# Two gathering stages joined into one, with the second layer's attention and routing cut into pieces behind them

## What was changed

`fox` and the two calls of `peer` (and `store`) become one function, `trunk`. GpSimd issues 512 pairs in one loop: group 0 and group 1 of layer 0, then group 0 and group 1 of layer 1. What layer 1 needs of a group ahead of its gathering (residual, norms, projections of k, q, v and gate, attention, output projection, query projection, key scores, routing) is a generator, `chain(g)`, on each engine. `Behind` runs the next piece of it after a given position of the gathering: `chain(0)` behind the pairs of layer 0's group 1, `chain(1)` behind those of layer 1's group 0. On VectorE a piece comes 14 positions later in its own loop than on TensorE, on ScalarE 5. The projections are plain float32 for 128 tokens at a time. The weights come as blocks of 2 MB (1024 x 512) through two buffers instead of three; 4 blocks come ahead of the first gather, 12 (adaLN vectors) behind the first group, and 14 in each of the two chains. `mlstm` and `adaln_vectors` are as they were. `EVERY = 0` leaves the branches with `on_dve` unused.

```diff
+    def part(self, eng, u, out, xT, first, count):
+
+        b, _ = self.units[u]
+        w = self.slots[b % self.n_slots]
+        if first == 0:
+            eng.wait_ge(self.loaded[b % self.n_slots], 16 * (b // self.n_slots + 1))
+        for c in range(first, first + count):
+            mm = eng.matmul(out[:, :], xT[:, c * P:(c + 1) * P], w[:, c, :], start=(c == 0), stop=(c == DC - 1))
+        if first + count == DC:
+            mm.then_inc(self.done, 1)
...
-def fox(nc, chip, a):
...
+class Behind:
+    def __init__(self, pieces, shift):
+        self.pieces, self.shift = pieces, shift
+        self.at = next(pieces) + shift
+
+    def upto(self, at):
+        while self.at is not None and self.at <= at:
+            tile = next(self.pieces, "end")
+            self.at = None if tile == "end" else at + 1 if tile is None else tile + self.shift
...
+def trunk(nc, chip, a, out):
+    LAYERS = 2
+    GROUPS = LAYERS * G
+    N = GROUPS * SEL
+    BLOCKS = GROUPS * PAIRS
+    ACT_SHIFT, DVE_SHIFT, POOL_SHIFT = 5, 14, 14 + U_SLOTS
...
+        blocks = [(a["peer_wq"][0], n * WCOLS, WCOLS, True) for n in range(4)]
+        blocks += [(a["kv_ada_w"], n * WCOLS, WCOLS, VECTOR) for n in range(4)]
+        blocks += [(a["ada_w"][1], G1 * D + n * WCOLS, WCOLS, VECTOR) for n in range(8)]
+        for _ in range(G):
+            blocks += [(w, n * WCOLS, WCOLS, GROUP) for w, first in ((wk, 0), (wq, 0), (wk, 2), (wq, 2), (wo, 0))
+                       for n in range(first, first + 2)]
+            blocks += [(a["peer_wq"][1], n * WCOLS, WCOLS, GROUP) for n in range(4)]
+        pj = Project(ph, blocks, slots=2)
+        VEC, VECTORS = PR_H, 12
...
+        ROW_AT, VEC_AT, VEC_EVERY = 8, 16, 8
+        VEC_END = VEC_AT + VEC_EVERY * (VECTORS - 1) + VEC_EVERY // 2
+        START = [SEL * (g + 1) for g in range(G)]
+        BATCHES = [2, 4]
+        END = [39, 46]
+        WQ_EVERY = 3
...
+            behind = Behind(roots(), POOL_SHIFT)
             for n in range(N + LAG):
                 if n < N:
                     if n % PER == 0:
                         eng.wait_ge(idx_done, n // PER + 1)
                     if n >= U_SLOTS:
                         eng.wait_ge(dot_done, n - U_SLOTS + 1)
+                    behind.upto(n)
                     gather(u_rows, n, ub[n % U_SLOTS], u_in[n % U_SLOTS])
                 if n >= LAG:
                     m = n - LAG
-                    if m >= V_SLOTS:
-                        eng.wait_ge(summed, m - V_SLOTS + 1)
+                    if m >= V_SLOTS and on_dve(m - V_SLOTS):
+                        eng.wait_ge(added, dve_before[m - V_SLOTS] + 1)
+                    elif m >= V_SLOTS:
+                        eng.wait_ge(summed, pe_before[m - V_SLOTS] + 1)
...
+                def project(u, out, xT):
+                    pj.part(eng, unit(g, u), out, xT, 0, DC // 2)
+                    yield None
+                    pj.part(eng, unit(g, u), out, xT, DC // 2, DC // 2)
+                eng.wait_ge(xq_done, 2 * g + 2)
+                yield from project(U_K, bank[4], B)
+                yield s + 10
+                yield from project(U_K + 1, bank[5], B)
+
+                yield s + 12
+                eng.wait_ge(F_done, g + 1)
+                eng.transpose(bank[7][:, 0:FX_H], Fr[:, g * P:(g + 1) * P], chip.ident[0:FX_H, 0:FX_H]
+                              ).then_inc(fcol_ps, 1)
+                eng.wait_ge(f_read, g + 1)
+                yield from project(U_Q, bank[6], C)
+                yield s + 14
+                eng.wait_ge(fcol_done, g + 1)
+                yield from project(U_Q + 1, bank[7], C)
+
+                yield s + 16
+                eng.wait_ge(hn_done, 2 * g + 1)
+                turn(pair[2], Dw).then_inc(h_turned, 1)
+                yield s + 18
+                eng.wait_ge(hT_done, 2 * g + 1)
+                yield from project(U_V, bank[4], B)
+                yield s + 20
...
+                yield s + 24
+                eng.wait_ge(v_done, g + 1)
+                eng.wait_ge(hT_done, 2 * g + 2)
+                eng.wait_ge(const_done, 1)
+                score(0)
+                yield from project(U_O, bank[6], C)
+                yield s + 26
+                yield from project(U_O + 1, bank[7], C)
+                yield s + 28
+                turn_weights(0)
+                yield s + 30
+                attend(0)
+                yield s + 31
+                eng.wait_ge(so_done, g + 1)
+                score(1)
...
+                yield e
+                eng.wait_ge(y_done, before[g] + BATCHES[g])
+                turn(pair[2], Dw).then_inc(y_turned, 1)
+                yield e + 2
+                eng.wait_ge(yT_done, g + 1)
+                yield from project(U_OUT, bank[6], B)
+                yield e + 4
+                yield from project(U_OUT + 1, bank[7], B)
+
+                yield e + 11
+                eng.wait_ge(xs_done, 2 * g + 2)
+                turn(pair[2], A).then_inc(x_turned, 1)
...
+                yield e + 13
+                eng.wait_ge(xn_done, 2 * g + 2)
+                turn(pair[2], C).then_inc(tok_turned, 1)
+                yield from query(0)
+                for j in range(1, 5):
+                    at = e + 13 + WQ_EVERY * j
+                    yield at
+                    turn_query(j - 1)
+                    if j < 4:
+                        yield from query(j)
+                    yield at + 2
+                    score_keys(j - 1)
...
+            behind = Behind(everything(), 0)
             for n in range(N):
-                g, k = divmod(n, SEL)
-                eng.wait_ge(v_in[n % V_SLOTS], 16 * (n // V_SLOTS + 1))
-                eng.wait_ge(diag_done, n + 1)
-                for half in range(2):
-                    cols = slice(half * 512, (half + 1) * 512)
-                    mm = eng.matmul(acc[g][:, cols], diag[n % DIAGS][:, :], vb[n % V_SLOTS][:, cols],
-                                    start=(k == 0), stop=(k == SEL - 1))
-                mm.then_inc(summed, 1)
-                if n >= VEC_AT and (n - VEC_AT) % 4 == 0 and (n - VEC_AT) // 4 < vectors:
-                    vector((n - VEC_AT) // 4)
-                if n == COLS_AT:
-                    columns()
-                if n == SPREAD_AT:
-                    res.pe(eng)
-                if n == TURN_AT:
-                    eng.wait_ge(res.row_done, 2)
-                    turn_to_tokens(1)
+                q, k = divmod(n, SEL)
+                if not on_dve(n):
+                    eng.wait_ge(v_in[n % V_SLOTS], 16 * (n // V_SLOTS + 1))
+                    eng.wait_ge(diag_done, pe_before[n] + 1)
...
+            def routes():
+                yield -DVE_SHIFT + 1
+                for i in range(1, 2 * PAIRS):
+                    yield from route(i)
+                for g in range(G):
+                    yield START[g] + END[g] + 20
+                    for i in range((G + g) * PAIRS, (G + g + 1) * PAIRS):
+                        yield from route(i)
...
+            def add_ffn(q):
+                g = q % G
+                if q:
+                    eng.wait_ge(x_ffn, q)
+                eng.wait_ge(summed, pe_before[SEL * (q + 1)])
+                eng.wait_ge(dve_step, step(eng.tensor_tensor(A, y, row_ffn[:, :], ALU.mult)))
+                eng.tensor_tensor(x[:, g, :], x[:, g, :], A, ALU.add).then_inc(x_ffn, 1)
...
+            behind = Behind(everything(), DVE_SHIFT)
+            for n in range(N):
+                q, k = divmod(n, SEL)
+                if k == 0:
+                    eng.wait_ge(copied, q + 1)
+                eng.wait_ge(u_in[n % U_SLOTS], 16 * (n // U_SLOTS + 1))
+                u = ub[n % U_SLOTS][:, :]
+                eng.scalar_tensor_tensor(out=u, in0=u, scalar=1.0, in1=x_tok[q % G][:, :], op0=ALU.mult,
+                                         op1=ALU.mult, accum_out=dot[:, n:n + 1]).then_inc(dot_done, 1)
+                if n == BATCH:
+                    normalise(0)
+                if n >= BATCH and n % BATCH == 2:
+                    weigh(n // BATCH - 1)
+                ahead.upto(n)
+                if n % PER == PER - 2 and n // PER + 1 < BLOCKS:
+                    normalise(n // PER + 1)
+                if n >= DVE_SHIFT and on_dve(n - DVE_SHIFT):
+                    add_v(n - DVE_SHIFT)
+                behind.upto(n)
             weigh(N // BATCH - 1)
-            add_residual(1)
-
-
-def store(nc, chip, out):
-    with ExitStack() as ctx:
-        stored = ctx.enter_context(nc.semaphore("stored"))
-        block = ctx.enter_context(nc.Block())
-
-        @block.sync
-        def _(eng):
-            for g in range(G):
-                eng.dma_start(out[g * P:(g + 1) * P, :], chip.x[:, g, :]).then_inc(stored, 16)
-            eng.wait_ge(stored, 16 * G)
+            add_ffn(3)
...
-        mixers = (mlstm, fox)
-        for layer, mixer in enumerate(mixers):
-            mixer(nc, chip, a)
-            peer(nc, chip, a, layer)
-        store(nc, chip, out)
```

(141 more changed lines are left out.)

983 lines of the change are left out of this document (502 added, 481 removed).

## The computation

```python
for l in range(DEPTH):                                  # DEPTH = 2, 256 tokens of 1024, all float32
    mod = cs @ ada_w[l] + ada_b[l]
    sh1, sc1, g1, sh2, sc2, g2 = jnp.split(mod, 6, axis=-1)
    xn = _ada_rmsnorm(x, mix_norm[l], sh1, sc1)
    if l == 0: y = _mlstm(xn, ...)
    else:      y = _fox(xn, b_w_qo, b_q_norm, b_w_out, k_sh, v_sh, f_cum)   # causal attention, 8 heads
    x = x + g1 * y
    xn = _ada_rmsnorm(x, ffn_norm[l], sh2, sc2)
    x = x + g2 * _peer(xn, peer_wq[l], peer_subkeys[l], peer_u[l], peer_v[l])
    if l == 0: k_sh, v_sh, f_cum = _shared_kv(x, cs, ...)

def _peer(...):   # per chunk of 128 tokens
    s = ...; idx, gate = top 16 of 16384 experts for each of 8 heads        # 128 experts for each token
    u_sel = jnp.take(u, idx, axis=0)                                        # rows of 1024 float32
    act = gelu(einsum('thkd,td->thk', u_sel, xc))
    v_sel = jnp.take(v, idx, axis=0)
    return einsum('thk,thkd->td', gate * act, v_sel)
```

## Where the time went without the edit

| | value |
|---|---|
| time, median of 3 | 1925.04 us |
| time of the profiled execution | 1929.11 us |
| its span | 1927.3 us |
| mean granted TensorE clock | 0.96 |
| DMA traffic | 653.66 MB, 339 GB/s over the span |
| busy: PE / DVE / ACT / POOL | 1547.9 / 1108.9 / 366.6 / 1006.0 us |

### One profiled run, no edit

One profiled execution on the slowest core, in us unless ns is written; L12 is line 12 of the kernel. 1 busy time (PEld: TensorE's weight loads), 2 busy tenths in 40 slices (PEclk: granted clock), 3 DMA queues, 4 the chain that ended last, 5 costly groups with the idle time before them and its releaser, 6 DMA issues. The chain is left out here.

```text
span 1927.3 us, 15072 instructions
## 1 busy us (share of the span) xinstructions
PE 1547.9 (80%) x4756; PEld 768.6 (40%) x4756; DVE 1108.9 (58%) x2496; ACT 366.6 (19%) x859; POOL 1006.0 (52%) x1088
## 2 busy tenths in 40 slices
PE   2999797799877777777787887977887777777777
PEld 2646582224322222222276866842232222222222
DVE  4524366746676675744256753476576766757442
ACT  0112012111211111111142431121112111111111
POOL 1101037765777777777200000277777777777772
PEclk9996898999999999999998968989999999999999
DMA  6963579999999999999664702699999999999996
GB/s 248 403 267 99 188 259 407 409 407 409 408 409 409 409 409 410 409 409 410 240 225 175 278 7 96 213 408 409 409 409 409 409 409 409 409 410 409 409 410 237
DMA packets 193650, 653.66 MB, mean 339 GB/s; under 512 B 20354, under 2 KB 21028, under 8 KB 190500
## 3 DMA queue, kind: packets, MB, share of 16 engines
q0 software_dynamic: 152064, 562.10, 73.7%
q1 hardware_dynamic: 40976, 89.47, 12.9%
q10 hardware_dynamic: 532, 1.13, 0.2%
HBM read 651.58 MB, written 1.05 MB: 339 GB/s over the span
## 5 line engine op out<-in xcount | busy, mean ns | idle before, releaser
L1403 PE MATMUL pair<-peer_v,peer_diag 128*128 128x512 f32 x2048 | 1002.4, 619 | 265.3 <-DMA peer_v<-in_peer_v,peer_idx 251.8
L1577 DVE SCALAR_TENSOR_TENSOR peer_u<-peer_u,pair 128x1024 f32<-128x1024 f32 x512 | 623.7, 1219 | 452.1 <-DMA peer_u<-in_peer_u,peer_idx 452.0
L1403 PEld LDWEIGHTS pair<-peer_v,peer_diag 128*128 128x128 f32 x2048 | 356.4, 191 | 906.9 <-DMA peer_v<-in_peer_v,peer_idx 601.9
L1326 POOL DMA_INDIRECT peer_u<-in_peer_u,peer_idx x512 | 483.5, 944 | 277.1 <-issue 110.7
L1326 POOL DMA_INDIRECT peer_v<-in_peer_v,peer_idx x512 | 486.6, 950 | 181.2 <-issue 135.8
L1459 ACT ACTIVATE peer_diag<-ident,peer_w 128x128 f32<-128x128 f32 x512 | 170.5, 392 | 561.8 <-DVE peer_w L1557 416.1
L404 PE MATMUL pair<-peer_xnT,peer_wst 128*128 128x256 f32 x512 | 113.0, 379 | 2.8 <-DVE peer_xnT L311 2.8
L404 PEld LDWEIGHTS pair<-peer_xnT,peer_wst 128*128 128x128 f32 x512 | 96.2, 190 | 15.9 <-DVE peer_xnT L311 3.4
L1452 ACT ACTIVATE peer_act<-peer_dot 128x8 f32<-128x8 f32 x64 | 13.3, 208 | 432.1 <-DVE peer_u L1577 432.1
L408 PE MATMUL pair<-ml_wst,ml_xnT 128*128 128x512 f32 x192 | 84.8, 604 | 0.9 <-ACT ml_xnT L746 0.9
L472 PE MATMUL pair<-fx_w_hi,fx_xhl 128*128 128x256 f32 x384 | 74.0, 293 | 0.0
(11 more groups left out here) (255 smaller groups left out, 1169.0 us busy)
## 6 DMA issues: line engine op xcount, KB each, us to landing
ml_ada_w<-in_ada_w POOLq DMA_DIRECT2D x16, 1024.0 KB, 8.2
peer_wst<-in_peer_wq SPq DMA_DIRECT2D x8, 2048.0 KB, 10.5
ml_wst<-in_a_w_in SPq DMA_DIRECT2D x6, 2048.0 KB, 20.3
fx_ada_w<-in_ada_w SPq DMA_DIRECT2D x24, 512.0 KB, 5.2
ada_ada_w<-in_ada_w SPq DMA_DIRECT2D x8, 1024.0 KB, 7.3
ml_ada_w<-in_ada_w POOLq DMA_DIRECT2D x16, 512.0 KB, 3.9
peer_wst<-in_kv_ada_w SPq DMA_DIRECT2D x4, 2048.0 KB, 19.9
peer_u<-in_peer_u,peer_idx POOLq DMA_INDIRECT x512, 16.1
```

The source lines that it names most:

```text
L1326: eng.indirect_dma_start(slot[:, :], None, rows, bass.IndirectOffsetOnAxis(ap=idx[:, i, k:k + 1], axis=0)).then_inc(landed, 16)
L1403: mm = eng.matmul(acc[g][:, cols], diag[n % DIAGS][:, :], vb[n % V_SLOTS][:, cols], start=(k == 0), stop=(k == SEL - 1))
L1577: eng.scalar_tensor_tensor(out=u, in0=u, scalar=1.0, in1=x_tok[g][:, :], op0=ALU.mult, op1=ALU.mult, accum_out=dot[:, n:n + 1]).then_inc(d ...
```

## Expected

DMA was taken to bound the kernel while gathering, full at 409 GB/s: 1925 - 290 - 8 + 174 = 1801 us, plus 44 us of losses, gives 1845 us, between 1805 and 1905 us.

## Measured

New time over old: 0.9692, so faster.

The changed kernel takes 1866.84 us, the median of four runs (1863.12 to 1869.14), against 1926.05 us for the kernel before; the ratio is 0.9692, 95% interval 0.967 to 0.9714. That is 59 us less, where 81 us less were forecast.

A forecast was written before the change was run, and what follows sets the result against it.

The forecast's parts named there:

- 290 us of lost gathering: Between layer 0's last gather (938.6 us) and layer 1's first (1238.2 us), DMA loses about 290 us, which the change removes.
- 8 us for the second start and drain: The second start and drain of the buffers, with the last barriers, goes as well: about 8 us saved.
- 34 more weight blocks: Inside the gathering 40 blocks of 2.1 MB travel instead of 6; 34 more at 5.13 us each add 174 us.
- the term of 44 us for all losses: Added to the 1801 us sum: about 20 us of DMA time lost per chain and a few at the start.
- the reason given for it: In chains: dense handovers between four in-order engines, ten v buffers covering some four pairs, two weight buffers making TensorE wait.
- the forecast had 40: Loss at the two chains: about 20 us of DMA time for each.
- 340 us of TensorE against 400 us of DMA: Window of 128 pairs with one chain: TensorE 223 + 97 + some 20, DMA 328 + 72; claimed to fit.
- The wait for late blocks that it named: In the chains, two weight buffers let TensorE wait for blocks sharing queues with gathers; part of about 20 us per chain.
- a standstill at each of some 25 handovers: Slower case: TensorE stands still a few us at each of some 25 steps per chain, stopping gathering; slower given 0.06.
- The bound that the forecast named for the other side, 1941 us: Handovers cost more than buffers hide: 70 us lost per chain, 1801 + 140 = 1941 us; slower given 0.06.

## Afterwards

### Why the prediction was right in direction and 22 us too low

**The main cause of the gain: the gap in gathering is closed, and what it costs is bytes.** The kernel is bound by its gathers, 512 pairs of 1.05 MB at 409 GB/s. Before, the last gather of layer 0 was issued at 938.6 us and the first of layer 1 at 1238.2 us; with the landing of the last one this was forecast as 290 us of lost gathering, with 8 us for the second start and drain. In the trace of before, the drain (161 GB/s from 930 to 960 us), the 278 us up to the first new gather and the start (269 GB/s in its first 12 us) add up to 300 us at 409 GB/s, so the 298 us hold. After the change GpSimd issues from 268.9 to 1845.3 us and never waits longer than 12.4 us. In place of the gap 34 more weight blocks of 2.1 MB travel between the gathers, forecast at 5.13 us each, 174 us. The first 12 blocks nearly confirm that price: while they travel the rate is 405 GB/s and not 409, some 0.3 us more for a block. The sum from the 1926 us measured beside it is 1926 - 290 - 8 + 174 = 1802 us. Measured are 1866.8 us, 65 us more, where the forecast had put 44 us for all losses.

**The step that failed: the term of 44 us for all losses, and the reason given for it.** By the rates, the profiled execution lost 45 us in the stretches with the chains and just behind them (the forecast had 40), 4 us while the first 12 blocks travelled, and 7 us behind the last chain, where the forecast had nothing. The forecast compared TensorE and DMA over a whole window of 128 pairs: 340 us of TensorE against 400 us of DMA, so slack of 60 us. But all the work of a chain sits behind the first 67 or so pairs. There TensorE needs 67 x 1.74 + 117 = 234 us (117 us for the chain), and DMA 67 x 2.56 + 72 = 243 us (72 us for its 14 blocks). There is next to no slack, and a wait of 6.8 us for one late weight block, after which a v gather waited 12.4 us for a buffer, is not made up. The rate there was 384 and 382 GB/s and not 409, which with the stretch just after the second chain makes 45 us of lost DMA time. The size put on the two chains, 40 us, was near, in part by luck, as 14 of the 45 us were gone once GpSimd's issues were short again (below), and the forecast had no such loss. The wait for late blocks that it named is real: 21.6 us of TensorE in eight waits. Waits for results of ScalarE and VectorE came to another 21 us in seven, the longest 9.5 us: not a standstill at each of some 25 handovers. With seven eighths of the chains' weight bytes left out (126 us of DMA), the kernel took 1825.7 us, only 41 us less, and TensorE was busy for 197.6 of 200 us inside the chain. With half of the chains' projection steps left out (97 us of TensorE), it took 1839.0 us, 28 us less, and TensorE's waits for late blocks grew to 65.6 us. Taking either load away leaves the other. With the same work and bytes, but the pieces spread over 1.3 times as many pairs, it took 1852.4 us, 14 us less.

**What the forecast did not have: GpSimd is a second bound, right beside DMA.** The forecast took GpSimd's issues as they were. Before, two issues of 0.945 us and two gaps of 0.30 us made 2.49 us for a pair, 0.07 us under DMA's 2.56 us. The change moves the tokens that VectorE multiplies with from PSUM to SBUF, as PSUM is needed for the chains. The issues then take 1.05 us in the mean, a pair 2.71 us. Behind the last chain, where no weights travel and TensorE is busy for 0.75 of the time, a pair takes 2.64 us and the rate is 399 GB/s, 7 us lost. That it is the placing is shown from both sides: this one thing done in the kernel before made it 28 us slower (1955.0 against 1926.4 us, ratio 1.007 to 1.0225), and undone in the changed kernel it brought the issues back to 0.95 us, the last stretch to 409 GB/s and the time to 1855.4 us, although that run began its multiplications 19 us later. Its losses with the chains and just behind them were 31 us instead of 45 us. The rate of 405 GB/s ahead of the chains stayed as it was, so that is not GpSimd's but the price of the 12 blocks. With the placing undone and the pieces spread as well it took 1840.8 us: the two gains add, and of the 45 us 14 us are left. An estimate for these: 28 blocks at 0.3 us more than forecast are some 9 us.

**The Trainium skill, SBUF — State Buffer, Who interferes with whom,** says that a VectorE instruction with two inputs in SBUF contends with a GpSimd instruction that reads SBUF. The traces agree: an issue has its column of indices in SBUF, and it grew from 0.94 to 1.02 us in the median when it met such a multiplication, to 1.9 us when that one had just begun, and to 4.16 us once, across three. That the reading of the indices is what is held up is inferred. The same section reports a probe in which a `tensor_tensor` did not stall a DMA, and infers that it takes only the read interface, while generating descriptors needs the write interface. The multiplication here is a `scalar_tensor_tensor` and the DMAs are gathers by an index column in SBUF; their issues are held up, and for them the measurement decides.

**The bound that the forecast named for the other side, 1941 us** by 70 us lost for each chain, asked for losses of 140 us; measured with the chains were 45 us.

**What stays open.** Of the 65 us, the rates explain 56 us and the later first gather (268.9 instead of 264.5 us) 4 us; some 5 us are not assigned. That later start belongs to the profiled execution more than to the change: the five variants of the changed kernel had their first gather between 264.2 and 265.6 us. How much of the loss a third weight buffer would return was not tried, though late blocks hold TensorE for 21.6 us and its clock falls behind the longest such wait (0.60 granted, eight records in 5.91 instead of 3.60 us).

### What to carry to other kernels

Work that fills a gap has to be weighed against the slack of the positions in which it is put, not against the slack of the stage: add up each engine over just those positions, and spread the work until none is full there. Behind a bandwidth bound look for the next engine on the same path: one that is 3% faster than the bound is a bound itself as soon as anything slows it. When buffers are moved between PSUM and SBUF for room, compare the duration of every engine's instructions before and after, also of those that the move does not touch.

### What the hardware showed that was not expected

With both operands of VectorE's 128x1024 multiplication in SBUF, its own duration stays (1219 ns before, 1224 ns after), but GpSimd's issue of an indirect gather, 0.94 us when undisturbed, is held up while the multiplication runs. Of the 1024 issues after the change, 414 had one running 0.13 us after their start, and 91% of these ended 0.79 to 0.83 us after the end of that multiplication; before the change it was 2 of 489. So the issue waits for the rest of the multiplication, and is not slowed in proportion: it takes 1.02 us in the median, up to 1.9 us when the multiplication has just begun, and 4.16 us where three follow each other. The cost shows on an engine whose instructions were not changed.

Weight blocks (rows of 2 KB) between gathers (rows of 4 KB) lower the rate of full DMA engines a little: 405 GB/s from 340 to 700 us with 12 blocks under way, 409 GB/s from 990 to 1100 us with none, at a DMA share of 1.03 in both. A block then lands after 12.5 to 21.7 us in the median, by matrix, where the blocks loaded ahead of the gatherings before took 10.5 us.
